# The sample's last two quarters routed during the dense product, and the last cached values loaded into the first cached keys' place

**Profiler page.** How to read it: one execution, slowest core, us unless ns; L and a number is a source line. 1 busy time by engine, 2 the same in 40 slices (tenths; PEclk the granted TensorE clock), 3 DMA queues, 4 the chain that set the end, 5 groups by cost and what they waited for, 6 DMA issues and landing times. The chain is left out here.

```text
span 1449.0 us, 12990 instructions
## 1 busy us (share of the span) xinstructions
PE 1164.9 (80%) x4321; PEld 793.3 (55%) x4321; DVE 992.3 (68%) x2236; ACT 294.4 (20%) x715; POOL 644.2 (44%) x570
## 2 busy tenths in 40 slices
PE   6999898874589877884766662378999999999998
PEld 3444763332256676643445552365666666666665
DVE  3521367897867696886676999998656666666665
ACT  1240210103301121230344343595000000000000
POOL 2100052347445553554454444656445454444452
PEclk9999999987768786895786785567999999999999
DMA  9976497667989969998698667777999999999997
GB/s 334 331 282 231 150 343 269 235 231 266 372 273 348 373 227 336 348 344 334 233 359 278 240 194 244 249 225 249 410 409 409 409 409 410 409 409 409 409 407 318
DMA packets 167059, 460.63 MB, mean 318 GB/s; under 512 B 14880, under 2 KB 36816, under 8 KB 166736
## 3 DMA queue, kind: packets, MB, share of 16 engines
q0 software_dynamic: 74784, 271.66, 50.6%
q1 hardware_dynamic: 92208, 188.14, 35.1%
HBM read 453.41 MB, written 6.34 MB: 317 GB/s over the span
## 5 line engine op out<-in xcount | busy, mean ns | idle before, releaser
L673 POOL DMA_INDIRECT rows_ring<-in_peer_u,expert x384 | 470.7, 1226 | 445.8 <-DVE dots L1606 348.2
L1606 DVE CUSTOM_DVE_ANT_0 rows_ring<-rows_ring,arena 128x1024 f32<-128x1024 f32 x384 | 459.5, 1222 | 132.4 <-DMA rows_ring<-in_peer_u,expert 129.8
L1261 PE MATMUL wide<-ring,arena 128*128 128x512 f32 x1024 | 442.1, 595 | 0.7 <-issue 0.7
L1261 PEld LDWEIGHTS wide<-ring,arena 128*128 128x128 f32 x1024 | 302.5, 296 | 139.9 <-issue 3.9
L1611 DVE SCALAR_TENSOR_TENSOR x<-rows_ring,dots,x 128x1024 f32<-128x1024 f32 x128 | 164.5, 1285 | 97.1 <-DMA rows_ring<-in_peer_v,expert 95.6
L673 POOL DMA_INDIRECT rows_ring<-in_peer_v,expert x128 | 127.7, 997 | 133.5 <-DVE x L1611 129.4
L914 ACT ACTIVATE hot<-iota,turned 128x128 f32<-128x128 f32 x256 | 81.0, 389 | 0.1
L945 PE MATMUL transB<-ident,arena 128*128 128x128 f32 x165 | 32.9, 330 | 29.5 <-ACT arena L706 17.1
L706 ACT ACTIVATE arena<-transB 128x512 f32<-128x512 f32 (+2 forms) x44 | 24.7, 565 | 149.8 <-PE transB L945 146.1
L1244 PE MATMUL accumA<-arena,hot 128*128 128x128 f32 x128 | 25.0, 357 | 35.0 <-ACT hot L917 25.4
L1244 PE MATMUL transA<-arena,hot 128*128 128x128 f32 x128 | 25.8, 365 | 30.6 <-ACT hot L917 23.8
(11 more groups left out here) (273 smaller groups left out, 1568.4 us busy)
## 6 DMA issues: line engine op xcount, KB each, us to landing
ring<-in_peer_v SPq DMA_DIRECT2D x128, 512.0 KB
arena<-in_w_in SPq DMA_DIRECT2D x15, 2048.0 KB, 16.3
ring<-in_w_in SPq DMA_DIRECT2D x9, 2048.0 KB
arena<-in_w_pq SPq DMA_DIRECT2D x7, 2048.0 KB, 10.8
ring<-in_w_pq SPq DMA_DIRECT2D x5, 2048.0 KB
arena<-in_w_out SPq DMA_DIRECT2D x4, 2048.0 KB, 7.9
arena<-in_w_br_a SPq DMA_DIRECT2D x3, 2048.0 KB, 7.6
ring<-in_w_br_b SPq DMA_DIRECT2D x3, 2048.0 KB
```

The lines of the kernel that those rows point to most:

```text
L673: pool.indirect_dma_start(rowbuf[:, n % ROWS, :], None, u_rows if n < U_ROWS else v_rows, index).then_inc(S(f"rows{n % ROWS}"), 16)
L1261: ins = pe.matmul(wide[:, 2 * t + half, :], dense[t][:, :, b], vblock[:, b % VBLOCKS, half * 512:half * 512 + 512], start=b == 0, stop=b = ...
L1606: v.tensor_tensor_reduce(row, row, h2[:, t, :], 1.0, 0.0, ALU.mult, ALU.add, dots[:, t, k:k + 1]).then_inc(S("row_used"), 1)
```

**Timings so far.**

| | us |
|---|---|
| median of three runs | 1447.33 |
| the profiled execution | 1450.86 |
| its span | 1449.0 |

**Task.**

```python
q = (hx @ w_pq).reshape(PEER_BLK, PEER_HEADS, PEER_DQ)      # 8 heads, 256 wide
s1 = einsum('nhd,kd->nhk', q[..., :half], c1)
s2 = einsum('nhd,kd->nhk', q[..., half:], c2)
v1, i1 = top_k(s1, 16)
v2, i2 = top_k(s2, 16)
cand = v1[..., :, None] + v2[..., None, :]                  # 16 x 16 sums of a head
sv, si = top_k(cand, 16)
e = (i1 * N_KEYS + i2)[si]
g = softmax(sv)
a = gelu(einsum('nhkd,nd->nhk', u[e], hx))
y = einsum('nhk,nhkd->nd', g * a, v[e])
...
o = softmax(q @ concat(cache_k, k).T * scale + bias) @ concat(cache_v, v)    # sample: 8 streams, two branches
```

**Modification.** The sample's routing quarters 2 and 3 move from m = 58.5 and 61.5 to 75 and 80, behind the start of the dense product; quarters 0 and 1 move by 0.5 and 2, and quarter 3 of the second tile from 39.5 to 42. The late quarters need places that the dense matrices do not cover: their scores are copied out of PSUM by ScalarE at m = 64.5, into the key lists of the prompt tiles and into the constant tables (now one tensor), and their work space is that of a mask. The cached values 6 and 7 land in the places of the keys, right behind the load of gate1, and no longer wait for earlier values to be used. The first dense matrix is built in another order, since the places of the keys now stay in use longer.

```diff
- [route_at(m) for m in (27.5, 31, 34.5, 39.5)],
- [route_at(m) for m in (52.5, 55.5, 58.5, 61.5)]]
+ [route_at(m) for m in (27.5, 31, 34.5, 42)],
+ [route_at(m) for m in (53, 57.5, 75, 80)]]
...
-ORDER = [[28, 29, 30, 31] + list(range(8)) + list(range(12, 20)) + list(range(8, 12)) + ...
+ORDER = [[28, 29, 30, 31] + list(range(4, 8)) + list(range(12, 20)) + list(range(4)) + list(range(8, 12)) + ...
...
+        space = routing_space(part(24576, 912))
+        late_space = routing_space(hot2[:, :, :].rearrange("p s c -> p (s c)"))
+
+        def scores_at(t, q):
+            if t < SAMPLE or q < 2:
+                return sc[:, QG * q:QG * q + QG, :]
+            flat = keys[:, :, :, :].rearrange("p t n s -> p (t n s)") if q == 2 else tables[:, 0:512]
+            return flat.rearrange("p (g k) -> p g k", g=QG)
...
# cache_load
                     if what == "k":
                         sp.wait_ge(to(C, "transposed"), batch(C, "cache", b2, hp2, 1) + 1)
+                    elif n < 6:
+                        sp.wait_ge(to(C, "pv_done"), b2 * PAIRS + hp2 + 1)
                     else:
-                        sp.wait_ge(to(C, "pv_done"), b2 * PAIRS + hp2 + 1)
-                dst = raw if what == "k" else vc
+                        sp.wait_ge(to(C, "transposed"), batch(C, "cache", 1, hp, 1) + 1)
+                dst = raw if what == "k" or n >= 6 else vc
...
# queue of loads
             for name in ("gate1", "gate2", "gate3"):
                 weights("sample", name)
+                if name == "gate1":
+                    cache_load("v", 6)
+                    cache_load("v", 7)
             sp.wait_ge(to(C, "gate_done"), 4)
             x_load(SAMPLE)
             for name in ("br_a", "br_b"):
                 weights("sample", name)
-            cache_load("v", 6)
-            cache_load("v", 7)
...
# ScalarE
                     yield query_at(L.name, q, 2, 1)
+                    if L is C and q >= 2:
+                        continue
...
+            def late_scores():
+                for q in (2, 3):
+                    yield DENSE[1][0]
+                    act.wait_ge(S("turned"), 2)
+                    act.wait_ge(to(C, "score_done"), q + 1)
+                    act.activation(scores_at(SAMPLE, q), chunks(C.score_banks[q % 2], QG), ACT.Copy).then_inc(
+                        to(C, "router_copied"), 1)
...
# start of the second dense matrix
-                        act.wait_ge(S("routed"), 12)
+                        act.wait_ge(S("routed"), 10)
...
# route, VectorE
+                    late = t == SAMPLE and q >= 2
+                    scores = scores_at(t, q)
+                    cand, pick, far, sk, found1 = late_space if late else space
...
                     yield at[2]
+                    if late:
+                        v.wait_ge(S("built"), 2 * TGROUPS)
```

More of the change, by code:

```diff
@@ L123 @@
 ROUTE = [[[-7, -7, -5, -5, -3, -3, 0]] + [route_at(2, 4), route_at(6), route_at(13.5)],
-         [route_at(m) for m in (27.5, 31, 34.5, 39.5)],
-         [route_at(m) for m in (52.5, 55.5, 58.5, 61.5)]]
+         [route_at(m) for m in (27.5, 31, 34.5, 42)],
+         [route_at(m) for m in (53, 57.5, 75, 80)]]
 DENSE = [(35, 44, 1.8), (64.5, 65, 4)]
-ORDER = [[28, 29, 30, 31] + list(range(8)) + list(range(12, 20)) + list(range(8, 12)) + [20, 21, 27] + list(range(22, 27)),
+ORDER = [[28, 29, 30, 31] + list(range(4, 8)) + list(range(12, 20)) + list(range(4)) + list(range(8, 12)) + [20, 21, 27] + list(range(22, 27)),
          list(range(TGROUPS))]
@@ L173, in build @@
         ident = sb("ident", [P, P])
-        ropet = sb("ropet", [P, 2, TILES, HD // 2])
-        ropei = sb("ropei", [P, 2, TILES, ID // 2])
+        tables = sb("tables", [P, 576])
+        ropet = tables[:, 0:192].rearrange("p (a t d) -> p a t d", a=2, t=TILES)
+        ropei = tables[:, 192:288].rearrange("p (a t d) -> p a t d", a=2, t=TILES)
+        hgain = tables[:, 288:544].rearrange("p (n d) -> p n d", n=4)
+        igain = tables[:, 544:576]
         gain = sb("gain", [P, D])
-        hgain = sb("hgain", [P, 4, HD])
-        igain = sb("igain", [P, ID])
         own = sb("own", [P, P])
@@ L256, in build, with routing_space @@
         prob = part(22528, 2048)
[L257 to L261, removed]
+        def routing_space(ap):
+            return (ap[:, 0:272].rearrange("p (h k) -> p h k", h=QH),
+                    ap[:, 272:784].bitcast(BF16).rearrange("p (j k n) -> p j k n", j=PEER_K, k=PEER_K),
+                    ap[:, 784:816].rearrange("p (h k) -> p h k", h=QH),
+                    ap[:, 816:848].bitcast(U32).rearrange("p (h k) -> p h k", h=QH),
+                    ap[:, 848:912].rearrange("p (n s) -> p n s", s=2))
+        space = routing_space(part(24576, 912))
[5 more added lines that the diff above has]
+            return flat.rearrange("p (g k) -> p g k", g=QG)
         qT_sample = chunks(part(25600, 512), PAIRS)
@@ L848, in queries @@
                         act.wait_ge(S("routed"), 4 * L.tile)
-                    act.activation(sc[:, QG * q:QG * q + QG, :], chunks(L.score_banks[q % len(L.score_banks)], QG),
+                    act.activation(scores_at(L.tile, q), chunks(L.score_banks[q % len(L.score_banks)], QG),
                                    ACT.Copy).then_inc(to(L, "router_copied"), 1)
+            def late_scores():
[5 more added lines that the diff above has]
+                        to(C, "router_copied"), 1)
             def softmax_exps(t):
@@ L885, in put @@
                         act.wait_ge(S("state_stored"), 16 * 15)
-                    elif t == 0 and first == 0:
+                    elif t == 0 and first == 4 * TOKENS:
                         act.wait_ge(to(C, "pair_scored"), 2 * PAIRS)
@@ L889, in put @@
                         act.wait_ge(to(C, "logits_read"), 2)
-                    elif t == 0 and first == 8 * TOKENS:
+                    elif t == 0 and first == 0:
                         act.wait_ge(to(C, "pv_done"), 2 * PAIRS)
@@ L925, in _ @@
                                          softmax_exps(SAMPLE), gelus(0), dense_weights(0), gelus(1), dense_weights(1),
-                                         gelus(SAMPLE))]
+                                         late_scores(), gelus(SAMPLE))]
             start_laid(between)
@@ L1089, in values @@
                     n = br * PAIRS + hp
+                    cached = vc if n < 6 else raw
                     if L is C:
@@ L1104, in values @@
                         for b in range(STREAMS):
-                            ins = pe.matmul(out[:, b * NEW:b * NEW + NEW], vc[:, n % 2, b, HD * odd:HD * odd + HD],
+                            ins = pe.matmul(out[:, b * NEW:b * NEW + NEW], cached[:, n % 2, b, HD * odd:HD * odd + HD],
                                             probT[:, hp % 2, p0 + b * NEW:p0 + b * NEW + NEW], start=False,
@@ L1513, in route @@
             def route(t):
-                L, scores = LANES[t], sc
+                L = LANES[t]
                 for q in range(4):
                     at = ROUTE[t][q]
-                    keyed = [lambda n: scores[:, QG * q + n, :], lambda n: rtop[:, n, :]]
+                    late = t == SAMPLE and q >= 2
+                    scores = scores_at(t, q)
+                    cand, pick, far, sk, found1 = late_space if late else space
+                    keyed = [lambda n: scores[:, n, :], lambda n: rtop[:, n, :]]
                     paired = [lambda n: cand[:, n, :], lambda n: sv[:, n, :]]
```

**Predicted.** The prediction took the dense product, 442.10 us without a gap, to set the end, so its start counts: 1447 - 28 (routing) - 18 (values) + 1 (copies) + 3 (row tail) is about 1405 us, 8 times in 10 between 1392 and 1422.

**Outcome.** The kernel now needs 2.5% less time.

The changed kernel takes 1413.52 us (median of four runs, 1410.4 to 1415.65) against 1449.94 us for the kernel before on the same chip: 36.4 us less, a ratio of 0.9748 (95% interval 0.9715 to 0.9781). The profiled execution took 1415.65 us, its span is 1413.9 us.

What follows compares the result with a forecast made beforehand.

Steps and rivals of the forecast that it cites:

- the forecast 956 us: At the start of the dense product: it should begin near 956 us, where it began at 1001.32 us before.
- The wait for the last cached values: Ahead of the dense product: TensorE's 19.86 us and VectorE's 20.40 us waits go with earlier loading; counted as 18 us gained.
- the gate loads would come later by a few us: In the load queue: loading the values earlier moves the gate loads back by one megabyte, a few us.
- Two routing quarters off the path: On VectorE ahead of the dense product: each quarter costs about 13.9 us, so moving two gains 28 us.
- The late score copies: In the second dense matrix's build: ScalarE's two late score copies fall into it and cost about 1 us.
- A tail of rows behind the product: At the kernel's end: rows may finish after the dense product, since most late routing hides inside it; 3 us added.
- the forecast's way to a slower kernel: Inside the dense product: gathers wait for late routing, 28 us fall on the rows, ending about 1473 us; slower had chance 0.02.

**Why the prediction was right, and where the missing 9 us went.**

The forecast was 1405 us, within 1392 to 1422; 1413.52 us was measured. The mechanism was right: the kernel's end is set by the dense product, which takes as long after the change as before (442.10 and 442.25 us), and the change lets it start 35.3 us earlier, at 965.99 instead of 1001.32 us. That earlier start is the main cause of the 36.4 us, and two pieces of VectorE's path make it. The sizes were less right than the total: the forecast counted from 1447 us where the kernel before came out at 1449.94 us, the gain was 36.4 instead of 42 us, and the product started 10 us later than the forecast 956 us. The steps one by one (rows are counted through the gathered rows of u, four to a position, so row 184 is position 46):

- **The wait for the last cached values**, put at 18 us. With the values loaded early and the routing left where it was, the kernel took 1433.99 us against 1449.36 us, and the product started 20.0 us earlier; TensorE, which had stood still 19.86 us for them, waited 0.69 us at the same place in the changed kernel. This term was about right. In the trace it was worth more, 24.4 us between rows 144 and 184; the changed kernel is only 16.2 us faster there, since a moved quarter (below) costs it 7.7 us. That 16.2 us lies near 18 us is in part luck: a price too low and a cost left out cancel. That the gate loads would come later by a few us did not happen: the last gate product of the sample started 6.1 us later in the trace, but VectorE was 5.8 us later already at row 144.
- **Two routing quarters off the path**, put at 28 us. The work removed is 27.0 us between row 184 and the start of the second build, so this price was right; but the stretch got only 25.5 us shorter. The failing step was to take VectorE's work for its time there. A wait of 8.2 us for the sample's first scores went as well (the first quarter now comes to them half a position later; with it back at its old place a wait of 6.7 us stood there again), and 9.7 us of new waits came. Those for the masks of the first build, which TensorE releases between its query products, grew from 4.6 to 11.0 us; those for rows from 6.1 to 9.0 us, 4.8 us of them at the end of the stretch, where GpSimd's gathers follow each other 1.65 us apart and VectorE takes 1.15 us a row. With one of the two quarters put back the kernel took 1423.54 us: a quarter of 13.5 us of work is worth 10 us there.
- **The second tile's last quarter, moved from position 39.5 to 42**, was not priced at all. It is the same work on the same engine, but at 39.5 it stands between rows that come late: with it put back there, row waits between rows 144 and 184 are 3.7 instead of 13.1 us and that stretch is 7.7 us shorter. The ratio to the kernel before is then 0.9691 (0.9644 to 0.9739) instead of 0.9748 (0.9715 to 0.9781); these intervals overlap, so the times alone would not show it. Moved alone in the kernel before, it lengthened the same stretch by 6.2 us, with row waits of 12.2 instead of 4.5 us; the kernel's ratio, 1.0026 (0.9997 to 1.0056), is not clear of one.
- **The late score copies**, put at 1 us: from the product that releases the build to the start of the dense product it was 78.7 us and is 79.2 us.
- **A tail of rows behind the product**, put at 3 us: none in the profiled execution. The last row ends at 1407.19 us and the product at 1408.24 us. That these 3 us did not come hid a part of the late start. VectorE's busy time inside the product grew from 272.27 to 295.65 us of 442 us, in time in which it had waited for rows, and the DMA share stayed 1.01. With it falls the forecast's way to a slower kernel, in which the gathers wait for the late routing and the rows end last at 1473 us. But the margin is small. In two other kernels with both late quarters, the one with the values loaded as before and the one with the sample's first two quarters at their old places, the last row ended 1.4 us behind the product (1434.03 against 1432.61 us, 1411.90 against 1410.45 us). The product took 439.81 us there: TensorE's granted clock was at its higher level in the product's first 5 us (1.00, 12 matmuls), where it was at the lower one in the changed kernel (0.50, 6 matmuls).

From row 144 on, the traces give 16.2 us (to row 184: the values, less the moved quarter) and 25.5 us less, and 0.6 us more for the build: 41.1 us. That the start moved by 35.3 us and not by 41.1 us is the 5.8 us lost ahead of row 144, the largest single part of the 10 us by which the start was missed. The kernel before with one quarter moved, the same program up to that row, showed 4.6 us of it, so I put it down to variation between executions; this is not shown for the whole of it. What part of the 36.4 us of the medians it distorts stays open, and so does why the run with the first two quarters at their old places spread from 1410.74 to 1423.66 us.

The two halves of the change don't add up in the medians: the routing moved without the values took 1438.02 us, 11.3 us less than before, the values alone brought 15.4 us, together 26.7 us, and the whole change 36.4 us. The moved quarter doesn't explain this, since it costs about the same with the values late (6.2 and 6.7 us) as with them early (7.7 us). From row 144 to row 261 in the traces the halves do add up (18.0 and 26.9 us against 41.7 us). The 95% intervals of the three ratios are 5 to 6 us wide to either side; what of the difference is more than that stays open.

**What to carry to other kernels.**

Work that leaves a path is worth its duration only until the next engine sets the pace: look at how fast the rows, loads or masks come that it stood between, and price the rest of the stretch by that. In an engine's fixed order a piece of work has a price of its own at every place: one that stands between late arrivals is cheap, and moving it along with others can cost some of what they bring (here 6 to 8 us of the stretch that it left, beside a gain of 36.4 us). A load that is small and late behind two large ones can be worth more than its transfer: here 19.86 us of waiting for half a megabyte went away with a free place elsewhere and an earlier place in the queue.

**What was not expected of the hardware.**

A gather of 128 rows of 4 KB takes GpSimd 0.94 us in the better cases, yet in the stretch where it issued one behind the other the slices took up to 1.99 us and starts stood 1.65 us apart on average; VectorE, at 1.15 us a row, then ran into it. And with 23 us more of VectorE's work inside the product (295.65 against 272.27 us) the stream of rows did not fall back: the product's stretch moved 400 GB/s after and 401 GB/s before. The Trainium skill says in "DMA: Bandwidth & Descriptors", section "Issuing engines are not separate DMA queues", that transfers issued by different engines run interleaved on the same 16 DMA engines. The trace agrees: in the stretch from 640 to 680 us, at a DMA share of 0.98, the gathers' packets take 63.8% of the 16 engines' time and those of the sync engine's loads 34.0%, and that is where single rows come late (13.1 us of waits). The sharing alone doesn't make VectorE wait: in the kernel before it was 62.5% and 34.1% in the same 40 us, with 1.8 us of waits for rows; there routing stood between the rows up to 673 us.
